# Expert weights through five slots of 4 MB instead of nine of 2 MB, with a loop of five experts a turn

**Profiler page.** How to read it: one execution, slowest core, us unless ns; L and a number is a source line. 1 busy time by engine, 2 the same in 40 slices (tenths; PEclk the granted TensorE clock), 3 DMA queues, 4 the chain that set the end, 5 groups by cost and what they waited for, 6 DMA issues and landing times.

```text
span 1409.0 us, 18161 instructions
## 1 busy us (share of the span) xinstructions
PE 1335.0 (95%) x7084; PEld 716.5 (51%) x7084; DVE 536.1 (38%) x973; ACT 379.6 (27%) x566; POOL 61.8 (4%) x124
## 2 busy tenths in 40 slices
PE   6999999999998999999999999999999999999996
PEld 6899988778897633333333333333333333333332
DVE  4778879777554412122222212122121221212212
ACT  5676677564454401001001100010000100001001
POOL 2000000001400000000000000000000000000000
PEclk9999999999999999999999999999999999999999
DMA  6543545536754899999999999999999999999995
GB/s 203 185 135 120 186 173 180 210 139 205 277 208 187 344 420 427 428 428 428 428 428 429 427 429 427 429 428 428 428 427 428 427 429 428 428 428 428 428 429 225
DMA packets 66873, 481.55 MB, mean 342 GB/s; under 512 B 5904, under 2 KB 7088, under 8 KB 42000
## 3 DMA queue, kind: packets, MB, share of 16 engines
q1 hardware_dynamic: 64704, 473.74, 82.3%
q0 software_dynamic: 2128, 7.24, 1.5%
HBM read 479.88 MB, written 1.08 MB: 341 GB/s over the span
## 4 chain that ended last, share of the span: by engine, by line
PE 64%; DMA 28%; DVE 4%; ACT 3%; issue 1%; SPq 0%; DVEq 0%; ACTq 0%
DMA ring<-in_w_dn 27%; PE bank L509 22%; PE bank L848 19%; PE bank L858 8%; PE bank L927 3%; PE bank L871 3%; DMA raw<-in_w_in 1%; PE bank L907 1%; PE bank L889 1%; DVE conv L1796 1%; PE bank L880 1%; ACT w_hi L1007 1%; DVE w_lo L1368 1%; PE bank L636 1%; PE bank L689 1%
## 5 line engine op out<-in xcount | busy, mean ns | idle before, releaser
L848 PE MATMUL bank<-ring,xe 128*64 128x512 f32 x2048 | 446.5, 594 | 1.0 <-DVE xe L1894 0.9
L848 PEld LDWEIGHTS bank<-ring,xe 128*64 128x64 f32 x2048 | 144.4, 137 | 298.4 <-issue 282.6
L858 PE MATMUL bank<-ring,ae 128*64 128x512 f32 x1008 | 227.2, 596 | 34.5 <-DMA ring<-in_w_dn 34.5
L1888 DVE TENSOR_TENSOR h<-bank,h 128x512 f32<-128x512 f32 x124 | 79.9, 687 | 260.7 <-PE bank L927 260.7
L1368 DVE TENSOR_TENSOR w_lo<-raw,w_hi 128x2048 fp32r<-128x2048 f32 (+1 forms) x66 | 152.5, 2314 | 54.9 <-ACT w_hi L1007 54.6
L509 PE MATMUL bank<-xta,w_hi 128*128 128x256 f32 x912 | 169.0, 286 | 0.3 <-issue 0.3
L858 PEld LDWEIGHTS bank<-ring,ae 128*64 128x64 f32 x1008 | 72.8, 137 | 186.7 <-issue 146.4
L1876 DVE TENSOR_SCALAR gg<-bank 128x512 f32<-128x512 f32 x32 | 22.1, 692 | 376.6 <-PE bank L848 376.6
L1301 ACT ACTIVATE gs<-gg 128x512 f32<-128x512 f32 x32 | 20.2, 630 | 457.9 <-DVE gg L1876 457.9
L509 PEld LDWEIGHTS bank<-xta,w_hi 128*128 128x128 f32 x912 | 140.8, 189 | 4.6 <-issue 3.4
L1007 ACT ACTIVATE w_hi<-raw 128x2048 fp32r<-128x2048 f32 (+1 forms) x66 | 124.7, 1894 | 58.9 <-DMA raw<-in_w_gate 18.3
(11 more groups left out here) (305 smaller groups left out, 1240.7 us busy)
## 6 DMA issues: line engine op xcount, KB each, us to landing
ring<-in_w_gu SPq DMA_DIRECT2D x128, 2048.0 KB, 35.1
ring<-in_w_dn SPq DMA_DIRECT2D x63, 2048.0 KB, 36.6
raw<-in_w_in SPq DMA_DIRECT2D x24, 1024.0 KB, 5.0
raw<-in_w_ssm_o SPq DMA_DIRECT2D x8, 1024.0 KB, 5.0
raw<-in_w_gate SPq DMA_DIRECT2D x8, 1024.0 KB, 5.1
raw<-in_w_ckv SPq DMA_DIRECT2D x8, 1024.0 KB, 5.0
gm<-decay_rows POOLq DMA_DIRECT2D x8, 512.0 KB, 4.4
raw<-in_w_attn_o SPq DMA_DIRECT2D x4, 1024.0 KB, 6.8
```

Of the source, the lines that this page charges most:

```text
L848: res = mm(bank[b][SLOTS * n:SLOTS * n + SLOTS, :], xe[:, 2 * k + kk, :], w[:, at:at + TN], start=False, stop=k == GU_TILES - 1 and kk == ...
L858: res = mm(bank[2][SLOTS * n:SLOTS * n + SLOTS, :], ae[:, 4 * q + kk, :], ring[m % RING][:, cols], start=False, stop=q == DN_TILES - 1 and ...
L1888: res = V.tensor_tensor(h[:, c, cols], bank[6 + n][:, :], h[:, c, cols], ALU.add)
```

**Timings so far.**

- time, median of 3: 1412.23 us (1411.8 to 1412.65)
- profiled execution, its own time: 1411.39 us
- its span: 1409.0 us
- TensorE busy: 1335.0 us (95%)
- DMA, bytes over the span: 481.55 MB, mean 342 GB/s
- DMA, 500 to 1380 us: 428 GB/s
- chain that ended last: PE 64%, DMA 28%, DVE 4%, ACT 3%
- ring loads: 2048 KB each: 128 of `w_gu`, 63 of `w_dn` and two halves

**Task.**

```python
def moe_ffn(u, w_router, b_router, w_gu, b_gu, w_dn, b_dn):   # u: 256 x 1024
    logits = t @ w_router + b_router
    top_v, top_i = lax.top_k(logits, TOP_K)                   # 4 of 32
    top_w = jax.nn.softmax(top_v, axis=-1)
    gate = jnp.sum(one_hot(top_i, 32) * top_w[..., None], axis=1)
    for e in range(32):
        gu = t @ w_gu[e] + b_gu[e]                            # w_gu[e]: 1024 x 2048
        g, up = jnp.split(gu, 2, axis=-1)
        g = jnp.minimum(g, 7.0)
        up = jnp.clip(up, -7.0, 7.0)
        act = (up + 1.0) * (g * jax.nn.sigmoid(1.702 * g))
        y = y + gate[:, e:e + 1] * (act @ w_dn[e] + b_dn[e])  # w_dn[e]: 1024 x 1024
# the layer ends with rmsnorm(h + y, final_norm_w)
```

**Patch.** The ring has five slots of 4 MB. A gate/up tile holds four rows a partition, 32 KB of neighbours, so an expert has two; its down weights are one tile, two runs of 16 KB a partition. The slots and small tiles are placed anew: some outputs go over their inputs (`gg`, `uu`), and the router's small tiles lie over `dts`. The first loads wait for other events. The loop runs five experts a turn. The last down tile comes in four parts of 1 MB, and `final_norm_w` is loaded after it.

```diff
-RING = 9
-UNROLL = 3
+RING = 5
+UNROLL = 5
+COLS = 136
...
-GU_TILES, DN_TILES = KD // 2, KD // 4
+GU_TILES, DN_TILES = KD // 4, KD // 8
...
-        ring_at = [arena + at * KB for at in (32, 48, 0, 92, 64)]
-        ring_at += [weights_at[held] for held in ("raw0", "w_hi0", "w_hi1", "w_hi2")]
+        ring_at = [arena + 32 * KB, arena + 64 * KB, weights_at["raw0"], weights_at["w_hi1"], arena]
...
-        ring = [place(f"ring{i}", [P, 4 * D], at=at) for i, at in enumerate(ring_at)]
+        ring = [place(f"ring{i}", [P, 8 * D], at=at) for i, at in enumerate(ring_at)]
...
-        w_gu = A["w_gu"][0].rearrange("e (t p k) n -> e t p (k n)", p=P, k=2)
-        w_dn = A["w_dn"][0].rearrange("e (h p j) n -> e h p (j n)", h=2, p=P)
+        w_gu = A["w_gu"][0].rearrange("e (t p k) n -> e t p (k n)", p=P, k=4)
+        w_dn = A["w_dn"][0].rearrange("e (h p j) n -> e p h (j n)", h=2, p=P)
...
-                if t == LAST_TILE["o", 1]:
-                    wait_read(sp, "gate", (1, 1))
-                    load_gu(0, 0, 0)
                 if t == LAST_TILE["cv", 0]:
                     sp.wait_ge(S("merged_hi"), KD // 2)
                     sp.wait_ge(S("mem_hi"), KD // 2)
-                    load_gu(1, 0, 1)
+                    load_gu(0, 0, 0)
...
-            sp.wait_ge(S("pe_tiles"), LAST_TILE["cq", 1] + 1)
+            sp.wait_ge(S("cross_hi"), CH)
+            load_tile(1)
+            sp.wait_ge(S("pe_tiles"), TD - 2)
+            sp.wait_ge(S("lo_done"), TD)
             load_tile(2)
-            sp.wait_ge(S("pe_tiles"), LAST_TILE["cv", 1] + 1)
+            sp.wait_ge(S("pe_tiles"), TD)
             load_tile(3)
-            sp.wait_ge(S("cprobs_made"), CH)
             load_tile(4)
-            sp.wait_ge(S("pe_tiles"), TD - 2)
-            load_tile(6)
-            sp.wait_ge(S("lo_done"), TD)
-            load_tile(5)
-            sp.wait_ge(S("pe_tiles"), TD - 1)
-            load_tile(7)
-            sp.wait_ge(S("pe_tiles"), TD)
-            load_tile(8)
-            sp.dma_start(fw[:, :], A["final_norm_w"].to_broadcast([P, D])).then_inc(S("fw_loaded"), 16)
...
-            for part in range(2):
+            for part in range(4):
                 cols = slice(2 * D * part, 2 * D * part + 2 * D)
-                sp.dma_start(ring[j % RING][:, cols], w_dn[experts[1], DN_TILES - 1, :, cols]
+                half = slice(2 * D * (part % 2), 2 * D * (part % 2) + 2 * D)
+                sp.dma_start(ring[j % RING][:, cols], w_dn[experts[1], :, part // 2, half]
                              ).then_inc(S(f"last_half{part}_loaded"), 16)
+            wait_tiles(sp, end * (UNROLL * TILES) + 3)
+            sp.dma_start(fw[:, :], A["final_norm_w"].to_broadcast([P, D])).then_inc(S("fw_loaded"), 16)
...
-                for kk in range(2):
+                for kk in range(4):
                     for b in range(2):
                         for n in range(2):
                             at = 2 * D * kk + D * b + TN * n
-                            res = mm(bank[b][SLOTS * n:SLOTS * n + SLOTS, :], xe[:, 2 * k + kk, :], w[:, at:at + TN],
-                                     start=False, stop=k == GU_TILES - 1 and kk == 1, skip_group_check=True)
+                            res = mm(bank[b][SLOTS * n:SLOTS * n + SLOTS, :], xe[:, 4 * k + kk, :], w[:, at:at + TN],
+                                     start=False, stop=k == GU_TILES - 1 and kk == 3, skip_group_check=True)
```

More of the change, by code:

```diff
@@ L197, in layer @@
         ident = place("ident", [P, P])
+        upto_at = top[0]
         upto = place("upto", [P, P])
@@ L203, in layer @@
         iota = place("iota", [P, 2 * SLOTS])
-        pick = place("pick", [P, ROUNDS * NE])
+        pick = place("pick", [P, COLS])
         halves = place("halves", [P, P])
@@ L208, in layer @@
         stat = place("stat", [P, 64])
+        gate4 = place("gate4", [P, NT, COLS], at=upto_at)
+        dts_at = top[0]
         dts = place("dts", [P, NT, SH])
@@ L212, in layer @@
         ddt = place("ddt", [P, SH])
+        logit = place("logit", [P, NT, NE], at=dts_at)
+        gate = place("gate", [P, NT, NE], at=dts_at + 256)
+        mask = place("mask", [P, NT, NE], BF16, at=dts_at + 512)
+        top8 = place("top8", [P, NT, 8], at=dts_at + 640)
+        idx8 = place("idx8", [P, NT, 8], U32, at=dts_at + 704)
+        last_pass = place("last_pass", [P, 1], I32, at=dts_at + 768)
         tmp_at = top[0]
@@ L281, in layer @@
         cpt = [put(f"cpt{i}", [P, NT, T]) for i in range(2)]
-        ring_at = [arena + at * KB for at in (32, 48, 0, 92, 64)]
-        ring_at += [weights_at[held] for held in ("raw0", "w_hi0", "w_hi1", "w_hi2")]
+        ring_at = [arena + 32 * KB, arena + 64 * KB, weights_at["raw0"], weights_at["w_hi1"], arena]
         assert len(ring_at) == RING
-        ring = [place(f"ring{i}", [P, 4 * D], at=at) for i, at in enumerate(ring_at)]
-        put, cur = overlay(80 * KB)
-        fw = put("fw", [P, D])
-        put, cur = overlay(16 * KB)
+        ring = [place(f"ring{i}", [P, 8 * D], at=at) for i, at in enumerate(ring_at)]
+        fw = place("fw", [P, D], at=ring_at[2])
+        put, cur = overlay(96 * KB)
         xe = put("xe", [P, KD, SLOTS])
@@ L292, in layer @@
         gg = put("gg", [P, TN])
-        gs = put("gs", [P, TN])
         uu = put("uu", [P, TN])
-        aa = put("aa", [P, TN])
         oex = put("oex", [P, TN])
-        back = put("back", [P, T])
-        gate4 = put("gate4", [P, NT, ROUNDS * NE])
-        assert cur[0] <= arena + 32 * KB
+        xg = put("xg", [P, TN])
+        assert cur[0] <= arena + 108 * KB
         put, cur = overlay(108 * KB)
@@ L302, in layer @@
         put, cur = overlay(122 * KB)
-        pos4 = put("pos4", [P, NT, ROUNDS * NE])
+        pos4 = put("pos4", [P, NT, COLS])
         sel = put("sel", [P, NT, SLOTS])
@@ L307, in layer @@
         bsd = put("bsd", [P, P], F32R)
[L308 to L313, removed]
+        back = put("back", [P, T])
         put, cur = overlay(116 * KB)
@@ L316, in layer @@
         assert cur[0] <= arena + 122 * KB
-        put, cur = overlay(84 * KB)
+        put, cur = overlay(96 * KB)
         u2t = put("u2t", [P, KD, T])
-        put, cur = overlay(84 * KB)
-        xg = put("xg", [P, TN])
-        put, cur = overlay(28 * KB)
+        put, cur = overlay(104 * KB)
         by_expert = put("by_expert", [P, NT, P])
@@ L402, in load_gu, with load_dn @@
                 sp.dma_start(ring[slot][:, :], w_gu[expert, k, :, :]).then_inc(S(f"ring{slot}_loaded"), 16)
-            def load_dn(slot, expert, q):
-                sp.dma_start(ring[slot][:, :], w_dn[expert, q, :, :]).then_inc(S(f"ring{slot}_loaded"), 16)
+            def load_dn(slot, expert):
+                sp.dma_start(ring[slot][:, :].rearrange("p (h n) -> p h n", h=2), w_dn[expert, :, :, :]
+                             ).then_inc(S(f"ring{slot}_loaded"), 16)
             for t, (n, i) in enumerate(ORDER_OF_TILES):
@@ L436, in load_tile @@
                     else:
-                        load_dn(m % RING, nth, r - GU_TILES)
-            sp.wait_ge(S("pe_tiles"), LAST_TILE["cq", 1] + 1)
+                        load_dn(m % RING, nth)
+            sp.wait_ge(S("cross_hi"), CH)
+            load_tile(1)
+            sp.wait_ge(S("pe_tiles"), TD - 2)
+            sp.wait_ge(S("lo_done"), TD)
             load_tile(2)
-            sp.wait_ge(S("pe_tiles"), LAST_TILE["cv", 1] + 1)
+            sp.wait_ge(S("pe_tiles"), TD)
             load_tile(3)
-            sp.wait_ge(S("cprobs_made"), CH)
             load_tile(4)
-            sp.wait_ge(S("pe_tiles"), TD - 2)
-            load_tile(6)
-            sp.wait_ge(S("lo_done"), TD)
-            load_tile(5)
-            sp.wait_ge(S("pe_tiles"), TD - 1)
-            load_tile(7)
-            sp.wait_ge(S("pe_tiles"), TD)
-            load_tile(8)
-            sp.dma_start(fw[:, :], A["final_norm_w"].to_broadcast([P, D])).then_inc(S("fw_loaded"), 16)
             sp.wait_ge(S("rounds_made"), 1)
@@ L466, in refill @@
                 if nth == len(experts) - 1 or r >= GU_TILES:
-                    load_dn(j % RING, experts[nth], r % GU_TILES)
+                    load_dn(j % RING, experts[nth])
                 else:
@@ L854, in down_tile @@
                 tile_loaded(u, m)
-                for kk in range(4):
+                for kk in range(8):
                     for n in range(2):
                         cols = slice(D * kk + TN * n, D * kk + TN * n + TN)
-                        res = mm(bank[2][SLOTS * n:SLOTS * n + SLOTS, :], ae[:, 4 * q + kk, :], ring[m % RING][:, cols],
-                                 start=False, stop=q == DN_TILES - 1 and kk == 3, skip_group_check=True)
+                        res = mm(bank[2][SLOTS * n:SLOTS * n + SLOTS, :], ae[:, kk, :], ring[m % RING][:, cols],
+                                 start=False, stop=kk == 7, skip_group_check=True)
                 res.then_inc(S("moe_tiles"), 1)
@@ L878, in turn_rows @@
                 for j in range(TK):
```

(28 more changed lines are left out.)

**Forecast.** From 500 us the weight stream was taken to bound the kernel, 29.4 us an expert against TensorE's 27.2 us. Rate -9, start +1.6 and tail +3.5 sum to -4 us: 1408 us, range 1402 to 1417 us.

**After the run.** About level: a run takes 0.29% less time than it did.

| | before | after |
|---|---|---|
| time, median | 1411.95 us (1410.12 to 1416.43, 20 runs) | 1408.18 us (1404.24 to 1414.09, 20 runs) |
| ratio, 95% interval | | 0.9971 [0.9963, 0.998] |
| profiled execution, its span | 1409.0 us | 1406.8 us |
| DMA, 600 to 1300 us | 299.66 MB, 428 GB/s | 302.76 MB, 433 GB/s |
| one expert in the DMA-bound part | 29.40 us | 29.10 us |

The account below looks back on a forecast made before the run.

Parts of the forecast that it names:

- The end is set by the weight stream from 500 us on, not by TensorE: From 500 us to the end: DMA needs 29.4 us an expert at 428 GB/s, TensorE about 27.2 us.
- The rate rises because packets cost 22 ns each and there are 304 fewer an expert, two thirds of which I count on: -9 us: Expert weight stream: 864 to 560 packets saves 0.42 us an expert, 13 us over 30.4 experts; about two thirds counted, -9 us.
- The 22 ns: Estimated cost per packet, from two DMA stretches: 20577 packets, 299.66 MB in 704 us and 33620 packets, 69.38 MB in 203 us.
- The start loses 0.7 MB, +1.6 us: Before 500 us: tile 1 waits for the last cross-attention split, about 459.8 us; 21.0 MB loaded instead of 21.7 MB, +1.6 us.
- The tail loses 3.5 us, as the second last expert's down product waits for all of its 4 MB: Stream's end: all 7.3 us of that product start once 4 MB landed, 9.8 us before the stream ends; about +3.5 us.
- the forecast of -4 us: Whole kernel: sum of rate -9, start +1.6 and tail +3.5 us, giving 1408 us.

**Why the time came out as predicted, and for another reason.**

The changed kernel took 1408.18 us where 1408 us was forecast, and the kernel before took 1411.95 us. The main cause of the gain is a faster weight stream, 29.10 us an expert instead of 29.40 us, because fewer packets go to slots that start off a multiple of 256 bytes, where each takes its DMA engine some 7 ns longer. Before, all 768 data packets of an expert went to such slots, five of the nine starting 32 bytes below a multiple and four 128 bytes past one; after the change it is 205 of 512, those of two slots in five. Part of that are the longer rows, which mean fewer packets, and part are 32 bytes by which a small tile grew, which moved the slots behind it. With only these 32 bytes added, the kernel before fell from 1411.95 us to 1404.2 us (ratio 0.994 [0.9923, 0.9956]) and from 29.40 to 29.18 us an expert: its five moved slots then took 4.840 us for 2 MB instead of 4.902 us, and the four that stayed 4.894 us instead of 4.895 us. With the 32 bytes added to the changed kernel, which puts its slots off the multiple again, that one rose to 29.24 us an expert and 1413.7 us. So the 32 bytes are worth 0.22 us of the 0.30 us with the old rows and 0.14 us with the new ones.

Point by point:

- *The end is set by the weight stream from 500 us on, not by TensorE.* Right: the DMA engines are full (100.4% of their time) from 600 to 1300 us, and 32 bytes that moved only addresses moved the end by 7.8 us.
- *The rate rises because packets cost 22 ns each and there are 304 fewer an expert, two thirds of which I count on: -9 us.* The size was right by luck, -0.30 x 30.4 = -9.2 us (30.4 experts come after 500 us), and the cause was in the main wrong. This is the step that failed. With gate/up in 16 KB rows again (256 packets more) an expert took 0.08 us more, with the down weights in 32 KB rows too (128 fewer) 0.04 us less: 5 ns a packet both times, a mean of 2 ns in the slots at a multiple of 256 and 9 ns in the others. The 22 ns came from setting the expert stream against the dense part; they fit its 2 KB rows, and rows of 16 and 32 KB do not pay them. The number of transfers gave nothing (29.18 us with three or six an expert at 16 KB rows), nor did the ring's size (with the old transfers in the new ring 29.18 us, and in the old ring with 32 bytes more 29.18 us), nor the refill in steps of 4 MB (29.39 us in the old ring without the 32 bytes).
- *The start loses 0.7 MB, +1.6 us.* The term was mis-sized. The ring had 1.8 MB less at 500 us, worth 4.2 us at 428 GB/s. The second ring tile was issued at 461.3 us and not at 459.8 us. The event that it waits for came at 459.1 us in the kernel before (459.8 us is the end of the VectorE instruction that this event lets start), so it was 2.2 us late, but 2.0 us of that stood already at the first load of `w_out` (335.7 us instead of 333.7 us), before the new ring had loaded anything: between these two executions it is not the larger tile's doing. Right behind the first ring tile of 4 MB a 1 MB `w_ckv` tile took 13.7 us to land and stands in the chain of waits; with the same 4 MB loaded at half the rate it took 25.6 us. From the first issue of `w_out` to that event the kernel before needed 125.4 us and the changed one 125.7 us. The six further kernels with a first tile of 4 MB at full rate needed 127.4 to 129.9 us, the two others with 2 MB tiles 124.5 and 126.2 us, and the one with 4 MB at half the rate 139 us. So a 4 MB tile among short loads can cost some us, but this execution of the changed kernel hardly paid it. No run had the small first tile in the changed kernel.
- *The tail loses 3.5 us, as the second last expert's down product waits for all of its 4 MB.* Right: from the last data wait to the end of the last down product 18.5 us instead of 15.1 us. With the down tile loaded in two halves, each with a semaphore of its own, the changed kernel took 1405.18 us, 3.0 us less.

The sum of what was measured is -9.2 + 4.2 + 3.4 = -1.6 us, against -2.2 us in the spans of the two profiled executions and -3.8 us in the medians. By the landing times it closes better, so that the 4.2 us are somewhat high: the first 50.3 MB of expert weights have landed 2.8 us later (572.0 us instead of 569.2 us), the next 344 MB take 8.3 us less, and the tail costs 3.4 us, in sum -2.1 us. Why the medians lie 3.8 us apart is not explained; the twenty runs of the changed kernel spread over 10 us. That the forecast of -4 us met them, with one term from a wrong price and one less than half its real size, is luck.

So the change as such, larger slots and longer rows, costs some 7 us at start and tail. By its rows it is worth about 2.5 us where its slots lie now (0.08 us an expert) and 4.8 us with all slots off the multiple (29.24 us instead of 29.40 us). It is faster than the kernel before only because it happened to move three slots (1413.7 us with them off the multiple). The kernel with the old ring and the 32 bytes is 4 us faster than it.

In the Trainium skill, the page "DMA: Bandwidth & Descriptors", section "How a descriptor splits into AXI transactions", says that a descriptor that does not start at a multiple of 256 bytes begins its first transaction at the boundary below, and that the unused bytes still cost beats. It says so of bytes that are fetched, while the slots here are what is written. By the page's count, as an estimate, a 16 KB row takes 65 transactions instead of 64 at any start off a multiple, and a start 32 bytes past one wastes one beat, 128 past four, 32 below seven. The measured prices, 7.5, 6.8 and 7.7 ns a packet, hardly differ: they agree with a fixed cost of one transaction more and go against a cost by beats. Starts at 128 past a multiple are slow, so a multiple of 64 or 128 is not enough; the fast slots start at multiples of 1024 too, and no run tells whether 256, 512 or 1024 is the step.

**What to carry to other kernels.**

Where a stream of large loads is the bound, look at the start addresses of its destinations before its transfer sizes: 32 bytes of padding were worth 0.6% here, more than a rebuilt ring. The four slots over the dense weights still start 128 bytes past a multiple of 256. Moving them too would save another 4 x 0.054 x 6 / 9 = 0.14 us an expert, some 4 us, an estimate from the landing times that no run tried. When a change moves many things, ask what it moves by accident, and run the kernel before with only that. When two causes both act on the number of costly packets, what each is worth depends on which is taken first. A larger slot has its price where the stream ends, as its consumer waits for more bytes; loading the down tiles in two halves gave 3 us of it back. At the start, short transfers of another stream queue behind it.

**What the runs showed of the hardware that was not expected.**

- A 2 MB load in 16 KB rows took 4.840 us (433 GB/s) into a slot that starts at a multiple of 256 bytes, 4.895 us into one 128 bytes past such a multiple and 4.902 us (428 GB/s) into one 32 bytes below it. The difference is about 7 ns a packet, and the same for packets of 16 and of 32 KB.
- Twice as many packets for the same bytes, 16 KB instead of 32 KB, cost 2 ns a packet into slots at a multiple of 256 and 9 ns into the others.
- A 4 MB tile loaded as partitions 0 to 63 and then 64 to 127 ran at 210 GB/s with all engines shown as busy (100.6%); as even and odd partitions, again 64 a transfer, at 432 GB/s. So it matters which partitions a transfer fills, and a full engine share does not mean a full rate. Why is not shown. The Trainium skill, "DMA: Bandwidth & Descriptors", section "Where 436 GB/s comes from", counts 16 ports into the on-chip memory with a ceiling of 435.2 GB/s. Half of that, as an estimate 217.6 GB/s, is near the 210 GB/s, and the best stretch here, with all rows 32 KB, moved 303.24 MB in 700 us, 433 GB/s.
- The number of transfers, three or six an expert, made no difference that the traces show beyond their own few packets.
